# Branch merge and output projection as one stage over 256-token chunks, and stick-breaking attention unrolled over its heads

### What is the reference?

```python
def stick_breaking_attention(q, k, v):
    ...
        z = jnp.einsum('bqhd,bkhd->bhqk', q[:, lo:hi], k[:, :hi]).astype(jnp.float32) * scale
        ...
        log_keep = jnp.where(causal, jax.nn.log_sigmoid(-z), 0.0)
        after = lax.cumsum(log_keep, axis=3, reverse=True) - log_keep
        a = jnp.where(causal, jnp.exp(jax.nn.log_sigmoid(z) + after), 0.0)
        outs.append(jnp.einsum('bhqk,bkhd->bqhd', a.astype(v.dtype), v[:, :hi]))
...
        gate = jax.nn.sigmoid((gates + b_gate[layer]).reshape(B, S, N_BRANCH, D))
        merged = gate[:, :, 0] * (ya @ w_proj_a[layer]) + gate[:, :, 1] * (yb @ w_proj_b[layer])
        x = x + (merged @ w_out[layer]).astype(x.dtype)
        h2 = rms_norm(x, norm_ffn_g[layer])
        x = x + hierarchical_moe(h2, w_group[layer], b_group[layer], ...)
```

### What was edited?

Stick-breaking runs as one straight program of 320 units over eight heads, with no loop over pairs and with the gate matmuls spread over all of it; in each step, ACT and DVE evict the unit of four steps back before they do the sigmoids and the scan of the new one. `merge_branches` and `output_projection` become one function. It keeps both split weights in SBUF, and goes through eight chunks of 256 tokens: 8 units of 24 matmuls of 256 columns give a chunk's merged result, which stays in SBUF, while PE does the output projection of the two token tiles of the chunk before. The gates come in loads of 256 KB into two buffers, each sent off once the unit two back is split; x, the stores of x and of h2 share one row buffer each. Lines of the diff left out are marked with "...".

```diff
-    QUADS = [(u, g, ch) for u in range(2) for g in range(NC_) for ch in range(g, NC_)]
-    UNITS = [(u, g, ch, r) for u, g, ch in QUADS for r in range(4)]
+    QUADS = [(h, g, ch) for h in range(HB) for g in range(NC_) for ch in range(g, NC_)]
+    UNITS = [(h, g, ch, r) for h, g, ch in QUADS for r in range(4)]
...
-    NI, NGRP = 8, 16
-    ROUNDS = HB // 2
+    NI, NGRP = NG // 2 * NC_, 16
...
-            with act.Fori(0, ROUNDS) as i:
-                nc.scalar.copy(bias4[:, :], bias[:, bass.ds(i * 4, 4)]).then_inc(bias_set, 1)
-                for j in range(NSTEP + 2):
-                    if j < NU:
-                        sigmoids(i, j)
-                    for it in range(NI):
-                        if j == item_end(it) + 1:
-                            take_gate(i, it)
-                    if 0 <= j - EVICT < NU:
-                        take_hi(i, j - EVICT)
...
+            for j in range(NSTEP + 2):
+                if 0 <= j - EVICT < NU:
+                    take_hi(j - EVICT)
+                if j < NU:
+                    sigmoids(j)
+                for it in range(NI):
+                    if j == item_end(it) + 1:
+                        take_gate(it)
...
-            with dve.Fori(0, ROUNDS) as i:
-                for j in range(NSTEP + 2):
-                    if j < NU:
-                        scan(i, j)
-                    if 0 <= j - EVICT < NU:
-                        take_lo(i, j - EVICT)
...
+            for j in range(NSTEP + 2):
+                if 0 <= j - EVICT < NU:
+                    take_lo(j - EVICT)
+                if j < NU:
+                    scan(j)
...
-            with pool.Fori(0, ROUNDS) as i:
-                for j in range(NU):
-                    _, g, ch, r = UNITS[j]
-                    width, first = TC - OFF[j], ch % 2 * TC + OFF[j]
-                    unit(pool, scan_done, i, j)
-                    nc.gpsimd.tensor_tensor(sig[:, j % 5, 0:width], sig[:, j % 5, 0:width],
-                                            R[:, r, first:first + width], ALU.mult).then_inc(a_done, 1)
+            for j in range(NU):
...
-            with pe.Fori(0, ROUNDS) as i:
-                for j in range(NSTEP):
-                    if j < NU:
-                        scores(i, j)
-                    for m in range(upto[j - 1] if j else 0, upto[j]):
-                        gate_group(i, m)
-                    if 0 <= j - TURN < NU:
-                        turn_a(i, j - TURN)
-                    if j >= PROD and (j - PROD) % 4 == 0:
-                        product(i, (j - PROD) // 4)
+            for j in range(NSTEP):
+                if j < NU:
+                    scores(j)
+                for m in range(upto[j - 1] if j else 0, upto[j]):
+                    gate_group(m)
+                if 0 <= j - TURN < NU:
+                    turn_a(j - TURN)
+                if j >= PROD and (j - PROD) % 4 == 0:
+                    product((j - PROD) // 4)
...
+def merge_and_output_projection(nc, yaT, ybT, gates, wp_tiles, wo_d, x, g2, wr_d, ident_d, h2_d, out, logits):
+
+    CT = 2 * P
+    NCH = S // CT
+    NO = D // P
+    NR = GR + NE
+    NW = NO + KD
+    NS = 3
+    X1, H2, H2T = 0, 1, 2
+    pieces = [(0, 0), (0, 1)]
+    for n in range(NO):
+        pieces += [(0, n + 2)] * (n + 2 < NO) + [(1, n)]
...
+        wp_hi, wp_lo = sb("mo_wp_hi", [P, NO, KD, P], F32R), sb("mo_wp_lo", [P, NO, KD, P], F32R)
+        wo_hi, wo_lo = sb("mo_wo_hi", [P, KD, D], F32R), sb("mo_wo_lo", [P, KD, D], F32R)
+        m_hi, m_lo = sb("mo_m_hi", [P, 2, NO, CT], F32R), sb("mo_m_lo", [P, 2, NO, CT], F32R)
+        y_hi, y_lo = sb("mo_y_hi", [P, 2, 4, CT], F32R), sb("mo_y_lo", [P, 2, 4, CT], F32R)
+        rows = sb("mo_rows", [P, NS, D])
+        y = sb("mo_y", [P, 4, CT])
+        ga = sb("mo_gates", [P, 2, 2, CT])
...
+            def load_w(i):
+                m, n = pieces[i]
+                if i >= NS:
+                    sp.wait_ge(w_split, i - NS + 1)
+                src = wo_d[:, n, :] if m else wp_tiles[n, :, :, :].rearrange("p k c -> p (k c)")
+                sp.dma_start(rows[:, i % NS, :], src).then_inc(w_in[i % NS], 16)
+
+            def load_y(ch, br):
+                if ch or br:
+                    sp.wait_ge(y_split, 2 * ch + br)
+                src = (yaT, ybT)[br]
+                sp.dma_start(y[:, :, :], src[:, :, ch * CT:(ch + 1) * CT].rearrange("t p s -> p t s")).then_inc(y_in, 16)
+
+            def load_gates(u):
+                ch, n = divmod(u, NO)
+                if u >= 2:
+                    sp.wait_ge(m_split, u - 1)
+                sp.dma_start(ga[:, u % 2, :, :], gates[n::NO, :, ch * CT:(ch + 1) * CT].rearrange("b p s -> p b s")) \
+                    .then_inc(g_in[u % 2], 16)
+
+            load_y(0, 0)
+            load_w(0)
+            load_w(1)
+            load_y(0, 1)
+            load_gates(0)
+            load_gates(1)
+            load_w(2)
...
+            load_w(3)
+            load_y(1, 0)
+            for n in range(2, NO):
+                load_w(2 * n)
+                load_gates(n)
+                load_w(2 * n + 1)
+            load_gates(NO)
+            load_gates(NO + 1)
+            for ch in range(1, NCH):
+                load_y(ch, 1)
+                if ch + 1 < NCH:
+                    load_y(ch + 1, 0)
+                for u in range(ch * NO + 2, min((ch + 1) * NO + 2, NCH * NO)):
+                    load_gates(u)
...
+            pool.wait_ge(w_split, NW)
+            for n in range(NT):
+                here = slice(n * P, (n + 1) * P)
+                if n:
+                    pool.wait_ge(x1_stored, n * 16)
+                pool.dma_start(x1, x[here, :]).then_inc(x_in, 16)
+                pool.wait_ge(x1_done, n + 1)
+                pool.dma_start(out[here, :], x1).then_inc(x1_stored, 16)
+                pool.wait_ge(h2_ready, n + 1)
+                pool.dma_start(h2_d[here, :], h2).then_inc(h2_stored, 16)
...
+            nc.scalar.preload_act_table(ACT.Sqrt)
...
+            for ch in range(NCH):
+                if ch + 1 < NCH:
+                    round_y(ch + 1, 0)
+                    round_y(ch + 1, 1)
+                for v in range(2):
+                    n = 2 * ch + v
+                    if n:
+                        take_h2T(n - 1, 0)
+                        take_h2T(n - 1, 1)
+                    norm(n)
+                    if ch + 1 < NCH:
+                        for u in range((ch + 1) * NO + 4 * v, (ch + 1) * NO + 4 * v + 4):
+                            round_m(u)
...
+            def weigh(u):
+                v = u % 2
+                dve.wait_ge(unit_done, u + 1)
+                dve.wait_ge(g_in[v], (u // 2 + 1) * 16)
+                nc.vector.tensor_tensor(ga[:, v, :, :], ps_m[:, u % 3, :, :], ga[:, v, :, :], ALU.mult).then_inc(weighted, 1)
+                dve.wait_ge(weighted, u + 1)
+                nc.vector.tensor_tensor(ga[:, v, 0, :], ga[:, v, 0, :], ga[:, v, 1, :], ALU.add).then_inc(m_ready, 1)
...
+            split_y(0, 0)
+            split_w(0, 0)
+            split_y(0, 1)
+            split_w(0, 1)
+            for n in range(NO):
+                if n + 2 < NO:
+                    split_w(0, n + 2)
+                weigh(n)
+                if n:
+                    split_m(n - 1)
+                split_w(1, n)
+            split_m(NO - 1)
...
+            for ch in range(NCH):
+                if ch + 1 < NCH:
+                    split_y(ch + 1, 0)
+                    split_y(ch + 1, 1)
+                for v in range(2):
+                    n = 2 * ch + v
+                    norm(n)
+                    if ch + 1 < NCH:
+                        first = (ch + 1) * NO + 4 * v
+                        for u in range(first, first + 4):
+                            weigh(u)
+                            if u > first:
+                                split_m(u - 1)
+                            if u == first + 1 and n:
+                                take_logits(n - 1)
+                        split_m(first + 3)
+                    elif n:
+                        take_logits(n - 1)
+            take_logits(NT - 1)
...
+            def unit(u):
+                ch, n = divmod(u, NO)
+                if ch == 0:
+                    pe.wait_ge(w_split, turn_of[0, n] + 1)
+                if u >= 3:
+                    pe.wait_ge(weighted, u - 2)
+                for br in range(2):
+                    pe.wait_ge(y_split, 2 * ch + br + 1)
+                    for k in range(4):
+                        kk = br * 4 + k
+                        last = passes3(nc, ps_m[:, u % 3, br, :], wp_hi[:, n, kk, :], wp_lo[:, n, kk, :],
+                                       y_hi[:, br, k, :], y_lo[:, br, k, :], k == 0, k == 3)
+                last.then_inc(unit_done, 1)
...
+            for u in range(NO):
+                unit(u)
             pe.wait_ge(const_in, 48)
-            step(1, 1)
-            with pe.Fori(1, NT // 2) as i:
-                for u in range(2):
```

(252 more changed lines are left out.)

394 lines of the change are left out of this document (108 added, 286 removed).

### What did one profiled run look like?

The page is one execution under the profiler, slowest core; times in us unless marked ns, Lnnn a source line. Parts: engine busy times, 40 slices in busy tenths (PEclk is TensorE's granted clock), DMA queues, the critical chain, the costliest instruction groups (busy, mean ns, idle before and its releaser), DMA issues. The chain is left out here.

```text
span 3002.8 us, 42155 instructions
## 1 busy us (share of the span) xinstructions
PE 2663.2 (89%) x12779; PEld 2130.0 (71%) x12780; DVE 1645.3 (55%) x2268; ACT 1524.5 (51%) x2621; POOL 655.9 (22%) x726
## 2 busy tenths in 40 slices
PE   8898999499899899899699588748999999999997
PEld 6686777377677677677488477626777777777776
DVE  5302555376576566566555211177866667766673
ACT  4213776266566566566311233306765567766563
POOL 0100010144344344344100111002222222222221
PEclk9999999799999999999899799858999999999999
DMA  6472343957757866855565776528986668867683
GB/s 177 131 285 89 120 124 112 279 179 246 255 178 231 264 186 223 263 187 170 187 222 207 192 170 152 139 99 304 386 306 224 224 224 307 307 224 225 226 282 85
DMA packets 235811, 629.93 MB, mean 210 GB/s; under 512 B 22056, under 2 KB 81256, under 8 KB 229536
## 3 DMA queue, kind: packets, MB, share of 16 engines
q1 hardware_dynamic: 172944, 498.02, 47.7%
q0 software_dynamic: 62736, 130.29, 17.7%
HBM read 492.49 MB, written 135.73 MB: 209 GB/s over the span
## 5 line engine op out<-in xcount | busy, mean ns | idle before, releaser
L1034 POOL TENSOR_TENSOR sb_sig<-sb_sig,sb_R 128x512 f32<-128x512 f32 (+1 forms) x320 | 335.0, 1047 | 609.5 <-DVE sb_R L988 609.2
L909 ACT ACTIVATE sb_sig<-sb_z 128x512 f32<-128x512 f32 (+1 forms) x320 | 171.5, 536 | 315.8 <-PE sb_z L1056 314.1
L51 PE MATMUL ex_ps_h<-ex_wu_hi,ex_x_hi 128*128 128x512 f32 x816 | 322.1, 395 | 9.9 <-DVE ex_wu_lo L1783 9.9
L52 PE MATMUL ex_ps_h<-ex_wu_lo,ex_x_hi 128*128 128x512 f32 x816 | 318.9, 391 | 0.0
L53 PE MATMUL ex_ps_h<-ex_wu_hi,ex_x_lo 128*128 128x512 f32 x816 | 318.6, 390 | 0.0
L988 DVE TENSOR_TENSOR_SCAN sb_R<-sb_z,sb_R,sb_zeros 128x512 f32<-128x512 f32 x192 | 245.5, 1279 | 111.8 <-ACT sb_z L910 111.4
L1783 DVE TENSOR_TENSOR ex_wu_lo<-ex_w,ex_wu_hi 128x1024 fp32r<-128x1024 f32 x256 | 293.4, 1219 | 0.0
L1788 DVE TENSOR_TENSOR ex_wd_lo<-ex_w,ex_wd_hi 128x1024 fp32r<-128x1024 f32 x200 | 239.5, 1219 | 35.6 <-ACT ex_wd_hi L1739 35.6
L1732 ACT CAST ex_wu_hi<-ex_w 128x1024 fp32r<-128x1024 f32 x256 | 248.8, 1047 | 12.6 <-DMA ex_w<-in_w_exp 12.3
L51 PE MATMUL sb_psg<-sb_h_hi,sb_w_hi 128*128 128x512 f32 x512 | 210.0, 410 | 29.8 <-DMA sb_h_lo<-hT_d 16.5
L1063 PE MATMUL sb_pst<-sb_ident,sb_sig 128*128 128x128 f32 x1088 | 173.9, 275 | 50.3 <-DVE sb_aT_lo L996 49.8
(11 more groups left out here) (253 smaller groups left out, 5901.0 us busy)
## 6 DMA issues: line engine op xcount, KB each, us to landing
ex_w<-in_w_exp SPq DMA_DIRECT2D x384, 512.0 KB, 8.6
sb_h_hi<-hT_d SPq DMA_DIRECT2D x128, 512.0 KB, 4.4
sb_h_lo<-hT_d SPq DMA_DIRECT2D x128, 512.0 KB, 5.6
gates<-sb_go SPq DMA_DIRECT2D x64, 256.0 KB, 5.3
sb_w<-in_w_gate SPq DMA_DIRECT2D x9, 1024.0 KB, 15.8
h<-op_h SPq DMA_DIRECT2D x17, 512.0 KB, 4.3
nt_x<-in_x SPq DMA_DIRECT2D x16, 512.0 KB, 4.2
vhl<-nt_vo SPq DMA_DIRECT2D x16, 512.0 KB, 5.2
```

Source lines behind the costliest of these rows:

```text
L51: nc.tensor.matmul(out, w_hi, x_hi, start=first, stop=False)
L52: nc.tensor.matmul(out, w_hi, x_lo, start=False, stop=False)
L909: nc.scalar.activation(sig[:, j % 5, 0:width], z[:, j % 3, 0:width], ACT.Sigmoid, scale=HD ** -0.5)
L1034: nc.gpsimd.tensor_tensor(sig[:, j % 5, 0:width], sig[:, j % 5, 0:width], R[:, r, first:first + width], ALU.mult).then_inc(a_done, 1)
```

### What were the times without the change?

| stretch of the profiled execution, us | length | PE busy (matmuls) | DVE busy | ACT busy | granted clock |
|---|---|---|---|---|---|
| 545 to 1420, stick-breaking, last window of it | 185.00 of 875 | 170.75 (x884) | 125.46 | 116.22 | 0.99 |
| 1420 to 1462, end of it, start of the merge | 42.00 | 20.97 (x111) | 20.58 | 18.93 | 0.82 |
| 1462 to 1500, merge | 38.00 | 29.98 (x107) | 19.46 | 12.67 | 0.85 |
| 1500 to 1650, merge | 150.00 | 150.00 (x663) | 80.50 | 23.09 | 1.00 |
| 1650 to 1681, between the stages | 31.00 | 0.43 (x2) | 14.35 | 9.59 | 0.58 |
| 1681 to 1705, output projection | 24.00 | 22.28 (x93) | 2.67 | 5.03 | 0.91 |
| 1705 to 1940, output projection | 235.00 | 204.70 (x1037) | 41.45 | 71.99 | 0.97 |
| 2016 to 3002, experts | 986.00 | 931.69 (x4292) | 658.72 | 612.55 | 0.98 |

### What did the forecast say?

TensorE was taken to bound the stretch from stick-breaking to the logits, except where stages meet. 50 us from the fused stage and 25 us from the loop boundaries, together 75 us, gave 2930 us, range 2885 to 2975.

### Did it help?

The edit saved 2.3% of the run time.

The changed kernel takes 2933.99 us, the median of four runs (2923.69 to 2937.29 us), against 3003.42 us before: 0.9766 of it, 95% interval 0.9739 to 0.9792. That is 69 us less, where 75 us were forecast. The traces divide it quite differently from the forecast (the profiled execution of the changed kernel is the one of 2937.29 us).

What follows compares the result with a forecast made beforehand.

Steps and rivals of the forecast that it cites:

- The order: In each stick-breaking step, evicting the older unit first was said to perhaps shave or add little; no size given.
- The loop ends: In stick-breaking, three loop boundaries, each with a TensorE gap of 5.99 us, were to give about 8 us each, 25 in all.
- The start of the fused stage: First chunk of merge plus output projection: about 50 us, paced by 16 weight pieces, with TensorE doing only 22 us of units.
- the fused stage: Merge and output projection in one: about 445 us, against 494 us for the old two, so 50 us gained.
- The price of the weight work: At the fused stage's start, each of 16 weight pieces costs 1.05 us of rounding and 1.23 us of subtraction.
- The steady part: Fused stage: 256-column matmuls 0.12 us apart, a few us of stalls per chunk for gates landing after 2.2 us.
- the two old stages: Old merge and output projection together were taken to last from about 1446 to 1940 us, 494 us.
- The way to slower: Gates landing after 8.7 us cost 10 us in each of eight chunks, evict-first slows steady units 4%: 3030 us; chance slower 0.10.

### Why the time came out as forecast, and its parts did not

The main cause of the 69 us is a detail of the change that the forecast set at about nothing: in each step of stick-breaking, ACT and DVE now evict the unit of four steps back before they take up the new one. Put alone into the kernel before, this order brought 3000.9 us (the median of the kernel before, measured beside it) down to 2948.2 us, 53 us; with the old order put back into the changed kernel, it took 2962.6 us, 29 us more. The fused merge and output projection added 13 us (2947.2 us with the old two stages behind the new stick-breaking, 2934.0 us with the new one), and the unrolling next to nothing beside the order (stick-breaking took 831.8 us with the loop and the new order, 830.0 us without the loop).

**The order was mis-sized.** The forecast said that evicting first "may shave or add little". The profile before pointed at it: TensorE's transposes waited 49.8 us, in 88 pieces, for DVE's evictions. They were short (1.2 us at most), spread over the stage, and not at the loop ends at which the forecast looked. An eviction whose input was ready at 705.39 us stood behind a scan of 1.27 us in DVE's program and began at 706.17 us, and the next transposes needed its buffer. With the order alone, that wait fell to 3.1 us and the stage from 886.1 to 831.8 us, 54.3 us. The number itself agrees partly by chance: a wait for gate results grew by 16.0 us at the same time, and 23 us of the gain are shorter busy time of the same matmuls, which no list of idle time shows.

**The loop ends were sized about right, but the gain was not kept.** The forecast was 25 us for three boundaries, 8 us each, although the rows that it took this from (22.3 us of work in 30 us, where 27.6 us are usual) give 5.3 us each. With the new order, the three gaps of 6 us were still there under the loop, and without it they were gone, yet the stage only went from 831.8 to 830.0 us. TensorE instead waited 32.4 us for pieces of h, against 16.9 us. When the loads of the next head were spread out, four units between them, the waits fell to 17.4 us and the stage to 811.4 us: 20 us for the straight program, of which the three gaps are 18.3 us, given back in the changed kernel to a burst of loads in the queue that h uses. With the old order the straight program was worth 33 us (886.1 to 853.5 us), and the order alone 54 us, but both together 56 us: their sizes do not add.

**The start of the fused stage was too short in the sum.** The forecast gave the fused stage 445 us, and it took 494.7 us. Of these 50 us, 40 lie in the start. The forecast allowed about 50 us for the first chunk, paced by rounding and subtracting 16 weight pieces; with the matmuls of the first token tile (174 us for 16 tiles, 11 us each), x would be added to it at 61 us. Measured from the last matmul of stick-breaking, that add comes at 100.7 us. Of the 40 us between, 11 are the change of stages (11.15 us of idle TensorE ahead of the first matmul), which the sum left out, and 26 are the order of SyncE's queue: weight loads stood behind a gate load that waited for a split two units back, so each unit paid for the landing of a weight load (about 6 us) in full, 10.9 us per iteration. The remaining 3 us are not accounted for. With those gate loads sent from GpSimd, an iteration took 5.5 to 5.8 us, the start 74.4 us and the kernel 2909.4 us. The price of the weight work was right (1.05 us of rounding and 1.23 us of subtraction for a piece); what failed was taking the pieces to be bound by their work when their loads were bound by an event far down the chain. The Trainium skill, "DMA: Bandwidth & Descriptors", section "Anatomy of one DMA — SWDGE (gpsimd) path", says that a wait on a semaphore happens on the issuing sequencer ahead of the dispatch, and not in the DMA engines. The trace agrees: between 1384 and 1470 us SyncE's queue waited 59.0 us at six gate loads, with one or two weight loads behind each, the first of which had a free slot.

**The steady part nearly held.** Matmuls of 256 columns start 0.12 us apart, as forecast. From the first add of x to the last, the forecast leaves some 374 us (445 less 61 and 10 of tail); it took 383 us, with TensorE busy for 369.64. Gate loads landed after 3.6 us, not 2.2, and DVE waited 102.8 us for them in this part, but TensorE's waits for the merged result come to 12.7 us there.

That the forecast time, 2930 us, was near is luck: two errors had opposite signs, 31 us too little for stick-breaking (56 against 25), 36 too much for the fused stage (14 against 50). The second would be 50 us but for a third error: the forecast took 494 us for the two old stages, which between the same two events as the new stage lasted 508.4 us. The way to slower, gate loads that outlast TensorE's work together with a harmful new order, did not occur: the order was the gain.

### What carries over to other kernels?

In an engine's program, put the work that frees another engine's buffer, and whose input is ready, ahead of work that waits for something new; many short waits can add up to more than the visible gaps (49.8 us in 88 pieces here, against 18.3 us in three gaps). A load that waits for a late event holds up the loads behind it in its queue, as six gate loads did here: keep loads of different stages of a pipeline apart, and spread a burst of loads that are not urgent. After a change that should remove idle time, look for the wait that took its place before sizing the next one.

### What did the runs show of the hardware?

Sending six loads of 256 KB from another engine shortened the start of the fused stage by 26 us, although the data were the same; the start moved 150 GB/s in the changed kernel and 203 GB/s with the gates apart. The Trainium skill, "DMA: Bandwidth & Descriptors", section "Issuing engines are not separate DMA queues", says that starting DMAs on several engines at once only saves the time that the sequencer takes to start them, which is usually small beside the DMA. In this trace the time at the sequencer holds its wait too, and that was not small: up to 11.7 us at one gate load, against 4.4 us (median) for a gate load to land in this stretch.

In the changed kernel, a wait for a piece of h in stick-breaking cost TensorE more than its length: after an idle time of 3.91 us, matmuls of 512 columns start 0.43 us apart (803.42 to 803.85 us), where 0.23 us is the usual step (150 us for 663 matmuls in the old merge). The granted clock is 0.54 from 803.10 to 806.00 us, near the lower of its two levels (1.2 GHz), against 1.00 (2.4 GHz) from 790 to 798 us.
